# Gate products of an attention layer divided anew between the first and the last head, with VectorE's order in the last head changed

### What is the reference?

```python
def _diff_attend(qb, k_all, v_all, lam):
    s = jnp.einsum('bhmqd,bhmkd->bhmqk', qb, k_all).astype(jnp.float32) * (ATT_DK ** -0.5)
    p = jax.nn.softmax(s, axis=-1)
    a = (p[:, :, 0] - lam * p[:, :, 1]).astype(v_all.dtype)
    return jnp.einsum('bhqk,bhkd->bhqd', a, v_all)

def _diff_head_out(o, z, subln_g, lambda_init, w_out):
    o = rms_norm(o, subln_g) * (1.0 - lambda_init)
    o = o.reshape(o.shape[0], o.shape[1], ATT_WIDTH)
    return (o * jax.nn.silu(z)) @ w_out

def diff_attention_mixer(h, hc, w_in, w_out, ...):
    w_q, w_k, w_v, w_z = jnp.split(w_in, [...], axis=1)
    q = apply_rope((h @ w_q).reshape(B, L, ATT_HEADS, 2, ATT_DK), cos, sin)
    k = apply_rope((h @ w_k).reshape(B, L, ATT_HEADS, 2, ATT_DK), cos, sin)
    v = (h @ w_v).reshape(B, L, ATT_HEADS, ATT_DV)
    z = h @ w_z
    ...
```

### What was edited?

Four instead of three gate products are computed in the first head, alternately in banks 6 and 5; bank 5 holds the next head's query product before, and the product of gate 1 waits until that was copied. Gate products 2 and 3 stand one behind the other after the last group of transposes. Four instead of five are left for the last head, with a bank table of their own, in other places between the score products. In the last head VectorE takes maximum 1 ahead of the norm of the head before, and maxima 2 and 3 ahead of the first difference. ScalarE takes gate 3 out behind gate 2 in the first head.

```diff
--- before.py
+++ after.py
@@ -56,15 +56,17 @@
 LATE_MOD = [(0, j) for j in range(2 * KT, 3 * KT)] + [(1, j) for j in range(3 * KT)]
 MOD_PER_SLOT = 5
 
-EARLY_Z = 3
+EARLY_Z = 4
 LATE_Z = HEADS - EARLY_Z
 
 UNIT_RING, EARLY_RING = 5, 5
 FIRST_UNITS = 2 * KT
 
 
-LAST_Z = [(), (3,), (4,), (5, 6, 7)]
-LAST_COPIES = [(), (3,), (4,), (5, 6, 7)]
+EARLY_Z_BANK = (6, 5, 6, 5)
+LATE_Z_BANK = {4: 6, 5: 7, 6: 7, 7: 6}
+LAST_Z = [(), (4,), (), (5, 6, 7)]
+LAST_COPIES = [(), (4,), (), (5, 6, 7)]
 
 KEY_STEPS = [(0, 1), (2, 3), (4, 5, 6), (7,)]
 
@@ -253,7 +255,7 @@
             return prob[0:QROWS, s if g == HEADS - 1 else (0, 1, 1, 2)[s], :]
 
         def late_z_psum(t):
-            return ps[:, 7 - t % 2, 0:WIN]
+            return ps[:, LATE_Z_BANK[t], 0:WIN]
 
         def v_slot(p, tile):
             return (p * KEYT + tile) % VRING
@@ -479,8 +481,8 @@
 
         def early_z(t):
 
-            pe.wait_ge(*((v_copied, 6) if t == 0 else (z_done, t)))
-            window_product(ps[:, 6, 0:WIN], ("z", t), h_win).then_inc(z_ready, 1)
+            pe.wait_ge(*((v_copied, 6), (q_copied, 2), (z_done, 1), (z_done, 2))[t])
+            window_product(ps[:, EARLY_Z_BANK[t], 0:WIN], ("z", t), h_win).then_inc(z_ready, 1)
 
         def scale(kt):
 
@@ -542,6 +544,8 @@
 
                     pe.wait_ge(kv_hi, at_kv[("k", h)] + 1)
                     pe.wait_ge(q_copied, h)
+                    if h == 2:
+                        pe.wait_ge(z_done, EARLY_Z)
                     pe.wait_ge(v_copied, 3 * g + 2 if g > 0 else 5)
                     if g > 0:
                         pe.wait_ge(t_copied_act, 2 * g)
@@ -550,7 +554,7 @@
                     last = key_step(kt, h)
             last.then_inc(k_ready, 1)
             if h == 1:
-                attend(g, lambda: early_z(0), lambda: early_z(1), lambda: early_z(2))
+                attend(g, lambda: early_z(0), lambda: early_z(1), lambda: (early_z(2), early_z(3)))
             else:
                 attend(g, lambda: values(h, 0), lambda: values(h, 1), lambda: values(h, 2))
 
@@ -567,7 +571,7 @@
                 elif t == EARLY_Z + 1:
                     pe.wait_ge(normed, g)
                 else:
-                    pe.wait_ge(z_done, t - 1)
+                    pe.wait_ge(z_done, t if LATE_Z_BANK[t] == LATE_Z_BANK[t - 1] else t - 1)
                 window_product(late_z_psum(t), ("z", t), h_win).then_inc(z_ready, 1)
         attend(g)
 
@@ -672,14 +676,17 @@
             nc.scalar.activation(rms[:], ps[:, 7, WIN:2 * WIN], ACT.Sqrt, bias=eps_shrunk[:],
                                  scale=RMS_SHRINK).then_inc(std_done, 1)
 
+        def early_gate(t):
+            act.wait_ge(z_ready, t + 1)
+            nc.scalar.activation(keep.og[:, EARLY_Z + t, :], ps[:, EARLY_Z_BANK[t], 0:WIN],
+                                 ACT.Silu).then_inc(z_done, 1)
+
         def filler(h, f):
 
             if h > 1:
                 value_copy(h, f)
             else:
-                act.wait_ge(z_ready, f + 1)
-                nc.scalar.activation(keep.og[:, EARLY_Z + f, :], ps[:, 6, 0:WIN],
-                                     ACT.Silu).then_inc(z_done, 1)
+                early_gate(f)
 
         act.wait_ge(c_in, 16)
         nc.scalar.activation(c_cols[:], c_cols[:], ACT.Silu).then_inc(c_done, 1)
@@ -734,6 +741,8 @@
             filler(h, 1)
             copy_transposed(g, 2)
             filler(h, 2)
+            if h == 1:
+                early_gate(EARLY_Z - 1)
             squares(g)
         g = HEADS - 1
         root(g - 1)
@@ -965,6 +974,19 @@
         for h in range(1, HEADS + 1):
             g = h - 1
             maximum(g, 0)
+            if h == HEADS:
+
+                maximum(g, 1)
+                norm(g - 1)
+                weigh(g, 0)
+                maximum(g, 2)
+                maximum(g, 3)
+                difference(g, 0)
+                weigh(g, 1)
+                difference(g, 1)
+                copy_transposed(g, 1)
+                copy_transposed(g, 3)
+                break
             if g > 0:
                 norm(g - 1)
             if 0 < g <= EARLY_Z:
@@ -984,17 +1006,15 @@
             late(h, 4)
             weigh(g, 1)
             difference(g, 1)
-            if h < HEADS:
-                key_rope(h)
-                key_add(h)
-                if g == 0:
-                    copy_transposed(g, 1)
-                query_rope(h)
+            key_rope(h)
+            key_add(h)
+            if g == 0:
+                copy_transposed(g, 1)
+            query_rope(h)
             if g > 0:
                 copy_transposed(g, 1)
-            if h < HEADS:
-                key_low(h)
-                query_low(h)
+            key_low(h)
+            query_low(h)
             copy_transposed(g, 3)
         g = HEADS - 1
         norm(g)
```

### What did one profiled run look like?

The page is one execution under the profiler, slowest core; times in us unless marked ns, Lnnn a source line. Parts: engine busy times, 40 slices in busy tenths (PEclk is TensorE's granted clock), DMA queues, the critical chain, the costliest instruction groups (busy, mean ns, idle before and its releaser), DMA issues. The chain is left out here.

```text
span 498.6 us, 7903 instructions; the slowest of 8 cores (489.5 to 498.6 us)
## 1 busy us (share of the span) xinstructions
PE 465.6 (93%) x3148; PEld 427.3 (86%) x3148; DVE 336.0 (67%) x480; ACT 241.9 (49%) x428; POOL 127.1 (25%) x100
## 2 busy tenths in 40 slices
PE   6769999997999999999999999999999999969992
PEld 3669899886889889979989988988988999969992
DVE  1575666479588578598577587754944455998834
ACT  2643464245635426534534464453555168667612
POOL 0410511010330111151111151101003037976222
PEclk9995999998899999999999999999999999978886
DMA  7999961140393020367020148110157467727301
GB/s 200 321 329 344 271 217 43 53 160 0 128 323 142 2 83 1 128 205 260 1 84 2 41 161 306 44 61 25 43 203 240 172 211 248 263 78 237 104 1 42
DMA packets 20920, 72.04 MB, mean 144 GB/s; under 512 B 2706, under 2 KB 4114, under 8 KB 20756
## 3 DMA queue, kind: packets, MB, share of 16 engines
q1 hardware_dynamic: 20884, 71.54, 42.9%
HBM read 71.01 MB, written 0.52 MB: 143 GB/s over the span
## 5 line engine op out<-in xcount | busy, mean ns | idle before, releaser
L347 PE MATMUL keep_ps<-at_wv_hi,at_h_hi 128*128 128x256 f32 x320 | 91.8, 287 | 0.0
L347 PE MATMUL keep_ps<-at_wv_lo,at_h_hi 128*128 128x256 f32 x320 | 90.2, 282 | 0.0
L347 PE MATMUL keep_ps<-at_wv_hi,at_h_lo 128*128 128x256 f32 x320 | 90.2, 282 | 0.0
L838 DVE TENSOR_REDUCE at_peak<-keep_ps 79x1 f32<-79x1280 f32 x32 | 47.5, 1484 | 57.1 <-PE keep_ps L387 57.1
L648 ACT ACTIVATE at_prob<-keep_ps,at_peak 79x1280 f32<-79x1280 f32 x32 | 42.5, 1329 | 80.1 <-DVE at_peak L838 44.6
L347 PEld LDWEIGHTS keep_ps<-at_wv_hi,at_h_lo 128*128 128x128 f32 x320 | 61.4, 192 | 0.0
L347 PEld LDWEIGHTS keep_ps<-at_wv_hi,at_h_hi 128*128 128x128 f32 x320 | 60.9, 190 | 0.3
L347 PEld LDWEIGHTS keep_ps<-at_wv_lo,at_h_hi 128*128 128x128 f32 x320 | 60.8, 190 | 0.0
L770 POOL TENSOR_SCALAR at_prob<-at_prob,at_weight 79x1280 f32<-79x1280 f32 x16 | 21.4, 1336 | 144.5 <-DVE at_weight L847 144.2
L338 PE MATMUL keep_ps<-at_h_hi,at_wk_hi 128*128 128x512 f32 (+1 forms) x192 | 49.9, 369 | 8.2 <-DVE at_h_lo L826 5.2
L1165 PE MATMUL keep_ps<-cf_h,cf_unit 128*128 128x158 f32 (+1 forms) x352 | 49.7, 307 | 0.0
(11 more groups left out here) (198 smaller groups left out, 857.2 us busy)
## 6 DMA issues: line engine op xcount, KB each, us to landing
cf_unit<-in_w_f SPq DMA_DIRECT2D x40, 512.0 KB, 4.6
at_unit<-in_mod_t SPq DMA_DIRECT2D x32, 512.0 KB, 6.5
at_unit<-in_w_f SPq DMA_DIRECT2D x16, 512.0 KB, 3.4
sx_x<-in_x_t SPq DMA_DIRECT2D x8, 640.0 KB, 17.5
at_kv_raw<-in_w_k SPq DMA_DIRECT2D x8, 512.0 KB, 7.3
at_kv_raw<-in_w_v SPq DMA_DIRECT2D x8, 512.0 KB, 4.2
at_unit<-in_w_scale SPq DMA_DIRECT2D x6, 512.0 KB, 17.2
at_unit<-in_w_shift SPq DMA_DIRECT2D x4, 512.0 KB, 15.7
```

What stands on the lines that cost most here:

```text
L347: last = nc.tensor.matmul(out, h[:, kt, tok], w[:, kt // 4, cols], start=(kt == 0 and part == 0), stop=(kt == KT - 1 and part == 2))
L838: nc.vector.tensor_reduce(peak[0:QROWS, s:s + 1], score_banks(g, s), AX.X, ALU.max, negate=True).then_inc(peak_done, 1)
```

### How long did it take before?

| what | value |
|---|---|
| time, median of 3 runs | 498.42 us (496.61 to 542.49) |
| profiled execution, its own time | 500.64 us |
| span of the slowest core (core 3) in it | 498.6 us |
| spans of the eight cores | 489.5 to 498.6 us |
| granted TensorE clock, mean of cores 0 to 7 | 0.970, 0.953, 0.970, 0.954, 0.977, 0.986, 0.983, 0.977 |

### What happened to the run time?

The edit hardly moved the run time (-0.46%).

The changed kernel took 496.5 us (median of 20 runs, 494.23 to 542.9), the kernel before 498.62 us (median of 20, 496.46 to 542.49). The ratio is 0.9954, with a 95% interval of 0.9934 to 0.9974: about 2.3 us less, between 1.3 and 3.3. In four of the 20 executions of the changed kernel and in three of the 20 of the kernel before the chip was in a slower state, with cores at a lower granted clock and a time of 514 us or more; every ratio here and every mean of core spans is taken over the other executions.

A forecast was written before the change was run, and what follows sets the result against it. TensorE was taken to bound the kernel where the change acts. 2.3 us from the first head plus 0.7 us from the last made 3.0 us less: 495.5 us, range 492.5 to 499.5 us.

The forecast's parts named there:

- First head: First head: with two banks the third gate product waits less, at full clock; next head's scores start about 2.3 us earlier.
- The following heads keep their lengths: Heads after the first: their lengths stay, so nearly all of the about 2.3 us gained reaches the end.
- Last head: Last head: a 2.24 us product leaves, TensorE waits about 1.9 us for gate 5's copy; transposes start 0.7 us earlier.
- the named danger: Last head: 1.9 us wait lowers the clock, gates 6 and 7 cost 4.7 us more; one chance in five in full.

### Why was the prediction right in its range, wrong in one step and short in another?

The prediction said 495.5 us, 3.0 us less than before, as 2.3 us from the first head, carried to the end, and 0.7 us from the last one. Measured were 496.5 us and a ratio of 0.9954, about 2.3 us less. That the sum came near is in part luck, as two errors offset each other: of the first head's gain 0.7 us instead of 2.3 reached the third head in the mean over the cores, and the last head gave 1.5 us instead of 0.7.

- **First head, right in its mechanism, its size right on three cores of eight.** It said that a second bank lets the third gate product start right behind the transposes, and that without the idle time the clock stays up. Measured: the wait for ScalarE fell from 2.38 us to none for the third product and 0.18 us for the fourth, each took 2.4 us at full clock, where the third one had taken 3.4 to 4.6 us with part or all of it at 1.2 GHz, and the stretch from the first gate product to the second head fell from between 18.95 and 19.89 us to 17.28 us: 1.7 us on five cores, 2.4 to 2.6 us on the three where the clock had been low for longest, 2.0 us in the mean. The 2.3 us had been worked out on the slowest core, which is one of these three. With the two banks alone, and three products, that stretch was 16.73 us; so the fourth product cost 0.55 us there.

- **"The following heads keep their lengths": wrong, and the main cause of the small result.** The second head took 39.6 to 39.8 us on six cores before (43.7 on the other two), and 40.7 to 43.7 us on all eight after the change. Together the first head's stretch and the second head took 59.4 us in the median before and 59.5 us after: the gain was given back within one head. In the mean over the cores 0.7 us of it was left. VectorE, which must sum up a loaded tile of modulation weights (a column) before it takes the second maximum, is ready 3.3 us after that column's load is issued, where it was ready 5.0 to 5.9 us after it; the load stands in SyncE's queue behind a load of value weights whose own condition did not move (both are issued 18.8 us after the first gate product in either kernel), so it lands 1.0 to 2.9 us too late. On five cores it came after GpSimd had begun to split the value weights, and then the sum ended 3.5 us after GpSimd's start, whether the column was 1.29 or 2.89 us late. Maximum, exponential and scores wait in turn, up to 2.52 us on TensorE, and on two cores the clock fell after it. With the second bank alone, and the last head as before, the column came up to 4.29 us late, and the ratio was 0.9988 (0.9964 to 1.0013): the first head's gain of 2.2 us came to nothing that can be measured. With the two column loads issued ahead of the value weights the second head took 39.55 to 39.77 us on all cores and the ratio fell to 0.9893 (0.9858 to 0.9929), some 3 us below the changed kernel. The prediction had looked at VectorE, ScalarE and TensorE of the second head as a block of fixed length; the row that would have told it was the load's issue time, with the two cores of before that already waited 1.43 and 1.90 us.

- **Last head, right way, too small.** It said 0.7 us, from one product fewer less a wait of 1.9 us for the copy of gate 5. Measured: 17.13 to 15.64 us, 1.5 us less on every core, and a wait of 1.27 us. The term that was mis-sized is the end of the last exponential, behind which gate 5 is copied: it was put near 376.5 us, which is 11.5 us after the last head began (364.99 us on that core), and measured 10.9 us after it (375.24 less 364.35); TensorE's wait began 10.0 us after it, as predicted. With maxima 2 and 3 one behind the other, and maximum 1 ahead of the norm, ScalarE takes the first two exponentials back to back and the last two almost so. The order alone, with five products left, gave 16.2 us; one product fewer with the old order gave 19.8 to 21.3 us and a ratio of 1.0038 (1.0010 to 1.0066). So the 1.5 us belong to neither half alone. (The wait exists as gates 5 and 6 share a bank; no run changed that bank table alone.)

- **The clock after the new wait, the named danger.** The prediction feared that the wait in the last head, put at 1.9 us, would bring the clock down. It did not at 1.27 to 1.30 us of wait, where the granted clock stayed at 1.00 on all eight cores; it did at 2.89 to 2.92 us, with the old order, again on all eight, where two products took 6.0 to 7.5 us instead of 4.6. What decided between the two was the order of the maxima.

Added up, the stretches give the measured time: 1.5 us of the last head and 0.7 us that the first two heads keep in the mean over the cores make 2.2 us, where 2.3 us (1.3 to 3.3) were measured. A second execution of each course bears out the 0.7 us: with VectorE's new order alone, which leaves the first two heads as before, they took 59.6 us in the mean, and in the changed kernel with the old order, which leaves them as after, 58.9 us. How late the column lands differs from core to core and from run to run (0.97 to 3.96 us in one more execution with the same load order), and how far that moves the slowest core, which is what is timed, is not shown.

### What carries over to other kernels?

When a wait is taken out of a stage, ask of the next stage what it needs that is not made in the part that got faster: a load whose issue hangs on another chain keeps its time and becomes the new end of the wait. The issue time of each load against the time at which its reader is ready, on all cores, shows how much gain such a stage can take up (here 5.0 us less a landing time of 4.4 to 6.2 us: 0.6 us at most). The Trainium skill's page "DMA: Bandwidth & Descriptors", section "Rules for kernel authors", gives the rule that would have served: issue the load early and wait for it late; here the run with the two loads ahead of the value weights bears it out, with 3 us.

### What did the runs show of the hardware that I had not expected?

- VectorE's sum of two 128x1024 inputs took 1.22 to 1.23 us alone. If it started while the first of GpSimd's two splits of the same size was running, it ended 3.5 us after that split's start; on the core where that was 0.04 us before the sum (the changed kernel with the old order) the sum took 3.45 us.
- The same load, behind the same other load, had landed 4.4 us after its issue on one core and 6.1 us on another in one execution (sums that waited for it started at 126.39 after an issue at 121.94, and at 128.71 after 122.60).
- After a wait of 2.5 us of TensorE the granted clock fell on some cores of an execution and not on others: of the five cores of the changed kernel that waited 2.5 us in the second head, three took 42.2 us with the clock at 1.00, and two 43.5 and 43.7 us with it at 0.50 for some us. In the kernel before, a wait of 2.37 to 2.38 us in the first head had brought it down on all eight cores.
